# Hybrid decoder layer on one core: moved weight splits in attention, another operand order in the first gate tile of the second half, earlier loads and row sums in the merge

## The chip, the core and the metric

The kernel runs on one NeuronCore of a Trainium2 chip. The metric is the device time of one execution in microseconds (us). Of the core's engines, TensorE (PE in the profile; PEld is its weight load) multiplies matrices, VectorE (DVE) and ScalarE (ACT) work elementwise, GpSimd (POOL) stores, loads and finishes outputs, and SyncE (SP) issues most of the transfers.

## The reference

One layer over 2048 tokens of width 1024, all in float32. `z = x @ w_in + b_in` is split into the inputs of three mixers and their gates: pooling over trailing windows, attention with a forget gate (8 heads of 64), and a state-space model. Each mixer's output is multiplied by a SiLU gate, lifted to 1024 columns and weighted by a sigmoid gate; their sum goes through the output projection, and a layer norm over the residual closes.

```
scores = q @ k.T / sqrt(64) + (fcum[t] - fcum[s]), masked causally
y_b    = softmax(scores) @ v * silu(gb)
gates  = sigmoid(zg)                                # 3 x 1024 columns
merged = gates[0]*(y_a@w_up_a) + gates[1]*(y_b@w_up_b) + gates[2]*(y_c@w_up_c)
out    = layer_norm(2**0.25 * x + merged @ w_out) * ln_g + ln_b
```

## The kernel before

Every float32 product is made of three reduced-precision matmuls: each operand is split into a high part and the rest (hi, lo), and hi·hi, lo·hi and hi·lo are added up in PSUM. ACT writes the high parts (a copy that rounds), DVE the low parts (a subtraction). The kernel has three stages: the projection (to 600.8 us of the profile), attention (to about 1550 us) and the merge.

**Attention** takes the 8 heads one after the other, some 118 us each: four in phase 0, four in phase 1. The projection of the 3072 gate columns is not in the first stage but fills PE in attention: phase 0 makes it for one half of the tokens, phase 1 for the other, and at the change of phases x is loaded anew and split anew (`x_hi` on ACT, `x_lo` on DVE, L1473). In each head six tiles of gate weights are used, `w_hi` and `w_lo`, in two buffers; a tile serves two pieces of 512 tokens, and a piece is 24 matmuls of 128x512 (L1577): 8 x_lo·w_hi, then x_hi·w_hi and x_hi·w_lo in turn. Piece 0 of a head stands ahead of the first query tile in phase 0's and phase 1's "start" slot of 30 matmuls.

PE's order in a head is written out: the scores of tile 0, the transposes of v (L1594), "start", and then for each query tile t of 16: the scores of tile t+1 (L1525, L1526, into one of three `s_ps`), a slot (t, 0) of some 8 gate matmuls, at even t from 2 on the values of tiles t-2 and t-1 (L1551, into `o_ps`), and the turn of tile t (L1537: transposes of the probabilities in `s_sb` into `t_ps`). DVE's order is: the low part of v (L1480); for each t the logits of tile t+1 (L1416, L1424, L1438: they free `s_ps` and give `neg_max`), at even t the output (L1447, after ACT's `o_low` L1345), and the low part of the turned probabilities, `pt_lo` (L1497). ACT's is: Exp (L1377), gate outputs (L1339), `o_low`, `pt_hi` (L1386). The function `fill_plan` gives the slots their counts, and says in which slot a new gate weight tile is split: `split_w` on ACT (L1328) and on DVE (L1408). Tile 1 is split at "start", tiles 2, 3, 4 and 5 at t = 2, 6, 10 and 13, the next head's first at "end". On DVE the split of slot (t, 0) comes behind `pt_lo` of t, ahead of the logits of t+2.

**The merge** works on 8 blocks of 256 tokens. For each of 8 tiles d of 128 columns, PE lifts the three mixers (L2004, into `u_ps`), DVE weights them by the gate (L1933), adds the three (L1941, L1945) and splits the sum (L1886); then PE multiplies by w_out (L2016 to L2031, into `h_ps`), and DVE makes the next block's operands (`split_y`, L1671 to L1683), the residual (L1893) and row sums (L1900 to L1907); ACT and POOL (L2053, L2055) finish the rows. A PE matmul of tile d needs the `u_ps` that DVE's L1933 of tile d-2 has freed. Block 0's gate tiles, the last weight tiles of w_up and those of w_out are loaded while it runs, all through SP's queue; gate tile 0 is loaded in attention, tiles 1 and 2 as the first loads of the merge. All engines pass a barrier (L1133) between attention and merge.

Of the kernel before, what the change touches and what calls it, by code (L numbers as in the profile page):

```python
# [18 lines left out]
F32 = mybir.dt.float32  # L19
# [33 lines left out]
EARLY, EARLY_SPLIT, LATE = 3, 2, 2  # L53
# [21 lines left out]
class Kept:  # L75


    def __init__(self, nc, ctx, early_at):
# [35 lines left out]
        self.y_out = [at(f"y_out{i}", 5, [P, 2 * P], skip=4 * (2 * BANK + i * 2 * P)) for i in range(2)]  # L114
        self.ln_g = at("ln_g", 5, [P, D])
# [20 lines left out]
        self.last_y_stored, self.gate0_loaded, self.passed = sem("last_y_stored"), sem("gate_loaded0"), sem("passed")  # L136
# [949 lines left out]
def fill_plan():  # L1086
# [35 lines left out]
FILL_SHORT = (9, 6)  # L1122
FILL_START, FILL_END, FILL_TAIL, FILL_BETWEEN, FILL_LAST = 30, 16, 22, 3, 3
# [4 lines left out]
def stage_attend(nc, io, scr, kept, ident, mask, x_hi, x_lo, x_raw, gw_hi, gw_lo, gw_raw):  # L1128
# [4 lines left out]
    with ExitStack() as ctx:  # L1133
# [19 lines left out]
        row_inv = kept.spare("row_inv", 0, [P, Q_TILES], 4 * Q_TILES)  # L1153
        pt_hi = sb("pt_hi", [P, Q_TILES, 2 * P], F32R)
        pt_lo = sb("pt_lo", [P, Q_TILES, 2 * P], F32R)
        o_low = sb("o_low", [HD, 2 * P])
# [37 lines left out]
        assert nc.sbuf_base <= kept.wu_at + 4 * (KT - EARLY_SPLIT) * KT * P  # L1194
# [3 lines left out]
        def _(sp):  # L1198
# [17 lines left out]
            for phase in range(2):  # L1216
# [16 lines left out]
                for u in range(2):  # L1233
# [14 lines left out]
                    if phase == 1 and u == 0:  # L1248
# [7 lines left out]
                        sp.dma_start(kept.gate0[:], gates[0][:, :, 0:BLOCK]).then_inc(kept.gate0_loaded, 16)  # L1256
# [67 lines left out]
        def _(act):  # L1324
# [21 lines left out]

            def split_kq(loaded):
# [20 lines left out]
            def body(at, in_phase, last):  # L1368
                for b in range(2):
# [4 lines left out]
                for t in range(Q_TILES):  # L1374
# [7 lines left out]
                    for j, (n, k0, keys) in enumerate(pieces(t)):  # L1382
                        if j:
# [4 lines left out]
                                       ACT.Copy).then_inc(t_hi, 1)  # L1388
                gates(at, in_phase, "end", last)
                if last:  # L1390
                    act.wait_ge(early_loaded, 16 * EARLY)
                    for i in range(EARLY_SPLIT):
                        act.activation(kept.wu_hi[:, KT - 1 - i], kept.early_raw[:, i], ACT.Copy).then_inc(kept.wu_high, 1)
# [5 lines left out]
                low_rows(at, 7)  # L1399
                gates(at, in_phase, "tail", last)  # L1400
# [4 lines left out]
        def _(dve):  # L1405
# [46 lines left out]

            def split_kq(n2):
# [22 lines left out]
            def body(at, in_phase, last):  # L1476
                for b in range(2):
# [4 lines left out]
                for j in splits("start", last):  # L1482
                    split_w(at, j)
                dve.wait_ge(f_loaded, at(16, 16))
                logits(at, 0)
                for t in range(Q_TILES):
                    if t + 1 < Q_TILES:
                        logits(at, t + 1)
                    if t % 2 == 0 and t >= 2:
                        output(at, t // 2 - 1, last)  # L1490
# [8 lines left out]
                    for j in splits((t, 0), last):  # L1499
                        split_w(at, j)  # L1500
                for j in splits("end", last):
                    split_w(at, j)
                if last:
                    for i in range(EARLY_SPLIT):
                        dve.wait_ge(kept.wu_high, i + 1)
                        dve.tensor_tensor(kept.early_lo[i][:], kept.early_raw[:, i],
                                          kept.wu_hi[:, KT - 1 - i].bitcast(F32), ALU.subtract).then_inc(kept.wu_split, 1)
# [3 lines left out]
                output(at, 7, last)  # L1511
                for j in splits("tail", last):
                    split_w(at, j)
# [4 lines left out]
        def _(pe):  # L1518
# [40 lines left out]
            def head(at, phase, final=False):  # L1559
# [3 lines left out]
                    def fill(slot):  # L1563
                        for _ in range(fill_counts[slot]):
# [3 lines left out]
                            k, (w, x) = ((r, (gw_hi, x_lo)) if r < KT else  # L1568
                                         ((r - KT) // 2, ((gw_hi, x_hi), (gw_lo, x_hi))[(r - KT) % 2]))
# [9 lines left out]
                            if r == KT - 1:  # L1579
# [83 lines left out]
def split_y(dve, kept, b, first=False):  # L1663
# [33 lines left out]
    else:  # L1697
        product(0)
        product(3)
# [10 lines left out]
def stage_merge(nc, io, scr, kept, out):  # L1710
# [3 lines left out]
    with ExitStack() as ctx:  # L1714
# [10 lines left out]
        for i in range(EARLY + LATE, KT):  # L1725
# [19 lines left out]
        gate_loaded = [kept.gate0_loaded, *(sem(f"gate_loaded{i}") for i in range(1, RING))]  # L1745
# [9 lines left out]
                "h_var", "h_root", "h_rstd", "h_norm", "h_scaled", "h_out", "h_part", "tail", "last_stored"))  # L1755

# [11 lines left out]
        def _(sp):  # L1768
# [17 lines left out]
            load_gate(0, 1)  # L1786
            load_gate(0, 2)
# [35 lines left out]
        def _(act):  # L1823
# [24 lines left out]
            def body(b, first, last):  # L1848
                for d in range(KT):
# [5 lines left out]
                    act.activation(m_hi[:, d], gate[d % RING][:, 0], ACT.Copy, scale=0.5).then_inc(m_high, 1)  # L1855
# [16 lines left out]
        def _(dve):  # L1872
# [11 lines left out]
            def split_m(b, d):  # L1884
                dve.wait_ge(m_high, b * KT + (d + 1))
                dve.scalar_tensor_tensor(m_lo[:, d], gate[d % RING][:, 0], 0.5, m_hi[:, d].bitcast(F32), ALU.mult,  # L1886
# [38 lines left out]
            def body(b, first, last):  # L1925
                if not first:
                    residual(b - 1, 1)
                for d in range(KT):
# [3 lines left out]
                    flat = gate[d % RING][:].rearrange("p g t -> p (g t)")  # L1932
# [6 lines left out]
                    g = gate[d % RING]  # L1939
                    dve.wait_ge(weighted, b * KT + (d + 1))  # L1940
                    dve.tensor_tensor(g[:, 0], g[:, 0], g[:, 1], ALU.add).then_inc(part_sum, 1)  # L1941
                    if d:
                        split_m(b, d - 1)
# [6 lines left out]
                split_m(b, KT - 1)  # L1950
# [220 lines left out]
```

## Time and profile before

| what | value |
|---|---|
| time, median of 3 runs | 1918.37 us (1917.96 to 1920.11) |
| the profiled execution's own time | 1922.81 us |
| its span in the profile | 1921.2 us |
| its mean granted TensorE clock | 0.997 of full |
| PE busy | 1891.6 us, 98%, 10349 matmuls |
| DVE busy | 1129.9 us, 59% |
| ACT busy | 724.1 us, 38% |
| POOL busy | 443.8 us, 23% |

The profiled execution is one run; its time stands 4.4 us above the median of the runs that were timed without this look. Busy shares are means over three unlike stages. An idle time in brackets is that of the engine before the instruction, with what ended it; PE's matmuls are pipelined and their ends modelled (0.39 us for one of 512 columns), so that PE's idle time is counted from a modelled end, and what a wait costs is the distance from start to start less that of matmuls that follow each other freely.

### The profile page before, as it was taken

Reading aid. Unit: us, or ns where it says so; the run is one execution under the profiler, and the core shown is the slowest. Engines: PE = TensorE matmul, PEld = TensorE weight load, DVE = VectorE, ACT = ScalarE, POOL = GpSimd, SP = SyncE. Lnnn points to the kernel's source line nnn. Section 1 sums busy time; section 2 is a strip of 40 time slices with the busy share of each in tenths; the row PEclk is TensorE's granted clock in tenths of the full one; section 3 lists DMA queues with packets and bytes.
Section 4 is the critical chain, followed back from the end, with each engine's and each line's share of the span. In section 5 each row is a group of like instructions: output and inputs, shape, how many; then the busy total and the mean of one; then the engine's idle time right before and its main releaser. Section 6 shows DMA issues by size and latency. Waiting matters only on the chain. (4 is left out here: it accounts for less than half of the span.)

```text
span 1921.2 us, 30722 instructions
## 1 busy us (share of the span) xinstructions
PE 1891.6 (98%) x10349; PEld 1609.6 (84%) x10349; DVE 1129.9 (59%) x2370; ACT 724.1 (38%) x1106; POOL 443.8 (23%) x565
## 2 busy tenths in 40 slices
PE   9999999999999999999999999999999999999998
PEld 7888887888887888888888788888888888999997
DVE  5553226654244655646566665565656688777776
ACT  3121013021024554555555655555555542121111
POOL 2938910498000000000100001000010002222332
PEclk9999999999999999999999999999999999999999
DMA  7232225332432143251523615234162296656643
GB/s 195 68 98 88 94 103 201 62 108 103 139 122 89 56 126 81 69 136 49 147 60 89 203 50 146 62 86 119 53 151 69 98 328 188 197 169 185 184 122 99
DMA packets 111337, 230.24 MB, mean 120 GB/s; under 512 B 11544, under 2 KB 61320, under 8 KB 107640
## 3 DMA queue, kind: packets, MB, share of 16 engines
q1 hardware_dynamic: 96752, 168.69, 28.0%
q0 software_dynamic: 13920, 59.46, 11.9%
q10 hardware_dynamic: 576, 1.05, 0.1%
q8 instruction: 38, 0.62, 0.1%
q14 instruction: 51, 0.42, 0.1%
HBM read 159.29 MB, written 69.27 MB: 119 GB/s over the span
## 5 line engine op out<-in xcount | busy, mean ns | idle before, releaser
L1577 PE MATMUL g_ps<-x_hi,w_hi 128*128 128x512 f32 x768 | 306.3, 399 | 0.0
L1577 PE MATMUL g_ps<-x_hi,w_lo 128*128 128x512 f32 x768 | 306.2, 399 | 0.0
L1497 DVE TENSOR_TENSOR pt_lo<-t_ps,pt_hi 128x512 fp32r<-128x512 f32 (+2 forms) x320 | 191.9, 610 | 131.1 <-ACT pt_hi L1386 127.8
L1577 PE MATMUL g_ps<-x_lo,w_hi 128*128 128x512 f32 x768 | 224.6, 407 | 2.2 <-PEq L1613 1.2
L756 PE MATMUL tile_ps<-x_hi,w_hi 128*128 128x512 f32 x720 | 223.7, 392 | 0.1
L756 PE MATMUL tile_ps<-x_hi,w_lo 128*128 128x512 f32 x720 | 221.8, 389 | 0.0
L756 PE MATMUL tile_ps<-x_lo,w_hi 128*128 128x512 f32 x720 | 221.7, 389 | 0.0
L1386 ACT ACTIVATE pt_hi<-t_ps 128x512 fp32r<-128x512 f32 (+2 forms) x320 | 169.7, 533 | 125.6 <-PE t_ps L1537 119.8
L1285 POOL DMA_DIRECT2D mixT<-y_out x63 | 33.8, 536 | 692.6 <-DVE y_out L1447 617.3
L1537 PE MATMUL t_ps<-ident,s_sb 128*128 128x128 f32 x1088 | 173.7, 275 | 2.1 <-DVE pt_lo L1497 1.6
L1424 DVE CUSTOM_DVE_ANT_0 s_sb<-s_ps,f_row 128x512 f32<-128x512 f32 (+3 forms) x288 | 160.5, 597 | 12.6 <-PE s_ps L1526 12.6
L316 ACT ACTIVATE w_hi<-w_lo_raw 128x1024 fp32r<-128x1024 f32 x47 | 49.8, 1061 | 313.2 <-DMA w_lo_raw<-in_w_tiles 313.2
L1577 PEld LDWEIGHTS g_ps<-x_hi,w_lo 128*128 128x128 f32 x768 | 145.2, 189 | 25.4
L1577 PEld LDWEIGHTS g_ps<-x_hi,w_hi 128*128 128x128 f32 x768 | 145.5, 189 | 25.0
L1537 PEld LDWEIGHTS t_ps<-ident,s_sb 128*128 128x128 f32 x1088 | 131.1, 140 | 39.7 <-DVE pt_lo L1497 7.5
L1377 ACT ACTIVATE s_sb<-s_sb,neg_max 128x128 f32<-128x128 f32 (+15 forms) x128 | 153.4, 1198 | 15.7 <-DVE neg_max L1438 15.7
L756 PEld LDWEIGHTS tile_ps<-x_hi,w_hi 128*128 128x128 f32 x720 | 134.6, 188 | 29.4 <-issue 1.4
L756 PEld LDWEIGHTS tile_ps<-x_lo,w_hi 128*128 128x128 f32 x720 | 135.2, 188 | 28.1
L756 PEld LDWEIGHTS tile_ps<-x_hi,w_lo 128*128 128x128 f32 x720 | 135.2, 188 | 28.1
L1577 PEld LDWEIGHTS g_ps<-x_lo,w_hi 128*128 128x128 f32 x768 | 136.3, 189 | 26.0 <-DVE x_lo L1473 2.4
L2004 PE MATMUL u_ps<-y_hi,wu_hi 128*128 128x256 f32 x512 | 144.2, 282 | 5.3 <-DVE gate L1933 3.4
L2004 PE MATMUL u_ps<-y_lo,wu_hi 128*128 128x256 f32 x512 | 144.4, 282 | 0.0
(314 smaller groups left out, 3601.9 us busy)
## 6 DMA issues: line engine op xcount, KB each, us to landing
w_lo_raw<-in_w_tiles SPq DMA_DIRECT2D x95, 512.0 KB, 3.8
gateT<-g_out SPq DMA_DIRECT2D x96, 256.0 KB, 3.0
gate<-gateT SPq DMA_DIRECT2D x64, 384.0 KB, 5.3
qkvT<-zout SPq DMA_DIRECT2D x24, 512.0 KB, 3.3
x_lo_raw<-in_xT SPq DMA_DIRECT2D x20, 512.0 KB, 9.1
silT<-zout SPq DMA_DIRECT2D x16, 512.0 KB, 2.6
k_ll<-qkvT POOLq DMA_DIRECT2D x16, 512.0 KB, 7.0
q_st<-qkvT POOLq DMA_DIRECT2D x16, 512.0 KB, 8.9
```

The costliest lines, as they stand in the source:

```text
L316: act.activation(w_hi[par][:], w_raw[par][:], ACT.Copy).then_inc(w_split_hi, 1)
L756: last = pe.matmul(tile_ps[par][:, c * BANK:(c + 1) * BANK], w[par][:, k, :], x[:, k, c * BANK:(c + 1) * BANK], start=(k == 0 and j == 0), ...
L1285: pool.dma_start(scr["mixT"][bass.ds(row, HD), p * 2 * P:(p + 1) * 2 * P], y_out[p % 2]).then_inc(y_stored, 16)
L1377: act.activation(row, row, ACT.Exp, bias=neg_max[t % 2][:], accum_out=row_sum[:, t:t + 1]).then_inc(p_ready, 1)
L1386: act.activation(pt_hi[:, k0 // P:(k0 + keys) // P, (t % 2) * P:(t % 2 + 1) * P], t_ps[n % 2][:, 0:keys].rearrange("p (k q) -> p k q", q=P ...
L1424: return dve.tensor_tensor_reduce(s_sb[t % 2][:, k0 + a:k0 + b], s_ps[n % 3][:, a:b], f, 1.0, -3e38, ALU.subtract, ALU.max, mx[t % 2][:, c ...
L1497: dve.tensor_tensor(pt_lo[part], t_ps[n % 2][:, 0:keys].rearrange("p (k q) -> p k q", q=P), pt_hi[part].bitcast(F32), ALU.subtract).then_i ...
L1537: last = pe.transpose(t_ps[n % 2][:, a * P:(a + 1) * P], s_sb[t % 2][:, k0 + a * P:k0 + (a + 1) * P], ident[:])
L1577: mm = pe.matmul(g_ps[c][:], w[j % 2][:, k, :], x[:, k, c * BANK:(c + 1) * BANK], start=(r == 0), stop=(r == 3 * KT - 1))
L2004: mm = pe.matmul(u_ps[d % 2][:, n, :], w, y[:, k, :], start=(k == k0 and j == 0), stop=(k == k1 - 1 and j == 2))
```

## The change

1. In `fill_plan` tile 1 is split at a new slot "head", ahead of v's parts on ACT and on DVE; tiles 2, 3, 4 and 5 at t = 4, 8, 10 and 14. On DVE the split of slot (t, 0) now comes behind the logits of t+1, ahead of the output and `pt_lo` of t.
2. In phase 1 the two pieces of a head's first gate tile are multiplied k by k: x_lo·w_hi, x_hi·w_hi, x_hi·w_lo of each k (`fresh`).
3. At the end of attention three w_up tiles are split instead of two: the first two on ACT ahead of the "end" gate output, the third behind the last output on both engines. `o_low` is placed elsewhere.
4. SP loads block 0's gate tiles 1 and 2 inside attention, into `gate_first` (in the place of `x_t`), ahead of w_up's late tiles and the first half of w_out, once tile 14 of the last head is turned.
5. In merge block 0 the residual and the row sums of its first 128 tokens (`row_sums`) stand between `product(0)` and `product(3)` of `split_y(1)`, no longer behind it.
6. POOL's two passes over 128x1024 of `finish` are made in halves of 512 columns.

```diff
-EARLY, EARLY_SPLIT, LATE = 3, 2, 2
+EARLY, EARLY_SPLIT, LATE = 3, 3, 2
...
+        self.gate_first = {d: at(f"gate_first{d}", 4, [P, 3, BLOCK], skip=4 * (d - 1) * D) for d in (1, 2)}
...
-    splits["start"].append(1)
+    splits["head"] = [1]
...
-                later = next(a for a in slots[n + 1:] if isinstance(a, str) or a[1] == 0)
-                splits[later].append(piece // NCH + 2)
+                at = W_SPLIT_AT.get(s[0])
+                splits[(at, 0) if at else "end"].append(piece // NCH + 2)
...
+W_SPLIT_AT = {1: 4, 5: 8, 9: 10, 12: 14}
...
+                        sp.wait_ge(t_full, (HEADS - 1) * PT_USES + pieces_to(Q_TILES - 2) + 2)
+                        sp.wait_ge(g_stored[0], 16 * (T_GATE + 2 * KT + 4))
+                        for d, place in kept.gate_first.items():
+                            sp.dma_start(place[:], gates[d][:, :, 0:BLOCK]).then_inc(kept.gate_loaded[d], 16)
...
             def body(at, in_phase, last):
+                for j in splits("head", last):
+                    split_w(at, j)
                 for b in range(2):
                     dve.wait_ge(t_hi, at(PT_USES, b + 1))
...
-                for j in splits("start", last):
-                    split_w(at, j)
                 dve.wait_ge(f_loaded, at(16, 16))
                 logits(at, 0)
                 for t in range(Q_TILES):
                     if t + 1 < Q_TILES:
                         logits(at, t + 1)
+                    for j in splits((t, 0), last):
+                        split_w(at, j)
                     if t % 2 == 0 and t >= 2:
                         output(at, t // 2 - 1, last)
...
-                    for j in splits((t, 0), last):
-                        split_w(at, j)
...
+                            fresh = phase == 1 and j == 0
+                            if fresh:
+                                k, (w, x) = r // 3, ((gw_hi, x_lo), (gw_hi, x_hi), (gw_lo, x_hi))[r % 3]
+                            else:
+                                k, (w, x) = ((r, (gw_hi, x_lo)) if r < KT else
+                                             ((r - KT) // 2, ((gw_hi, x_hi), (gw_lo, x_hi))[(r - KT) % 2]))
...
-                            if phase == 1 and j == 0 and r < KT:
+                            if fresh and r % 3 == 0:
                                 pe.wait_ge(x2_split, c * KT + k + 1)
...
         product(0)
+        if between:
+            between()
         product(3)
...
-            load_gate(0, 1)
-            load_gate(0, 2)
             load_wu(EARLY + LATE)
...
+                def row_sums():
+                    residual(b, 0)
+                    moments(b, 0)
+
                 if not last:
-                    split_y(dve, kept, b + 1)
-                residual(b, 0)
-                moments(b, 0)
+                    split_y(dve, kept, b + 1, between=row_sums if first else None)
+                if not first:
+                    row_sums()
                 normalise(b, 0)
...
-                pool.tensor_tensor(x_t[m][:], x_t[m][:], ln_g[:], ALU.mult).then_inc(h_scaled, 1)
+                for half in (slice(0, BANK), slice(BANK, D)):
+                    scaled = pool.tensor_tensor(x_t[m][:, half], x_t[m][:, half], ln_g[:, half], ALU.mult)
+                scaled.then_inc(h_scaled, 1)
```

DVE in the last head around t = 2, before: `y_out` and its copy are the output of t = 2, `pt_lo` is that of t = 2, and `f_last` opens the logits of tile 4.

```order
L1447 TENSOR_TENSOR y_out_103<-o_ps,o_low 64x256
L1451 COPY y_out_103<-o_ps 16x128
L1497 TENSOR_TENSOR pt_lo<-t_ps,pt_hi 128x3x128
L1408 TENSOR_TENSOR w_lo<-w_lo_raw,w_hi 128x1024
L1416 TENSOR_TENSOR f_last<-f_row,mask 128x128
L1424 ISA s_sb_95,mx_3720<-s_ps,f_row 128x512
```

DVE at the same place in the changed kernel:

```order
L1463 TENSOR_TENSOR y_out_103<-o_ps,o_low 64x256
L1467 COPY y_out_103<-o_ps 16x128
L1520 TENSOR_TENSOR pt_lo<-t_ps,pt_hi 128x3x128
L1432 TENSOR_TENSOR f_last<-f_row,mask 128x128
L1440 ISA s_sb_95,mx_3722<-s_ps,f_row 128x512
```

And DVE of the changed kernel at t = 4, from the end of the logits of tile 5 on:

```order
L1440 ISA s_sb,mx_3723<-s_ps,f_last 128x128
L1440 ISA mx_3723 128x1
L1454 TENSOR_REDUCE neg_max_3725<-mx_3723 128x1
L1424 TENSOR_TENSOR w_lo<-w_lo_raw,w_hi 128x1024
L1463 TENSOR_TENSOR y_out_104<-o_ps,o_low 64x256
L1520 TENSOR_TENSOR pt_lo<-t_ps,pt_hi 128x4x128
```

The split left the place between `pt_lo` and the next logits, and stands between logits and an output two tiles later.

PE at the head of the loop over phase 1's heads, before (the transposes of v, then the "start" slot):

```order
L1594 MATMUL t_ps<-ident,vT 128x64 x16
L1573 ISA
L1574 ISA
L1577 MATMUL g_ps<-x_lo,w_hi 128x512 x8
L1577 MATMUL g_ps<-x_hi,w_hi 128x512
L1577 MATMUL g_ps<-x_hi,w_lo 128x512
```

PE there in the changed kernel:

```order
L1619 MATMUL t_ps<-ident,vT 128x64 x16
L1598 ISA
L1599 ISA
L1602 MATMUL g_ps<-x_lo,w_hi 128x512
L1602 MATMUL g_ps<-x_hi,w_hi 128x512
L1602 MATMUL g_ps<-x_hi,w_lo 128x512
L1602 MATMUL g_ps<-x_lo,w_hi 128x512
L1602 MATMUL g_ps<-x_hi,w_hi 128x512
```

The eight x_lo matmuls no longer stand together; each is followed by the two x_hi matmuls of the same k.

DVE at the end of merge block 0, before (`mix` and `sil` are those of the next block; `x_t_96` is the residual of block 0's first rows):

```order
L1874 TENSOR_TENSOR wo_lo<-wo_raw,wo_hi 128x1024 x5
L1679 TENSOR_TENSOR mix_83<-mix_83,sil_87 128x512
L1679 TENSOR_TENSOR mix_86<-mix_86,sil_90 128x512
L1683 TENSOR_TENSOR y_lo<-mix_83,y_hi 128x512
L1683 TENSOR_TENSOR y_lo<-mix_86,y_hi 128x512
L1671 TENSOR_TENSOR sil_88<-sil_88,y_lo 128x512
L1671 TENSOR_TENSOR sil_89<-sil_89,y_lo 128x512
L1679 TENSOR_TENSOR mix_84<-mix_84,sil_88 128x512
L1679 TENSOR_TENSOR mix_85<-mix_85,sil_89 128x512
L1683 TENSOR_TENSOR y_lo<-mix_84,y_hi 128x512
L1683 TENSOR_TENSOR y_lo<-mix_85,y_hi 128x512
L1893 SCALAR_TENSOR_TENSOR x_t_96<-x_t_96,h_ps 128x1024
```

DVE there in the changed kernel:

```order
L1903 TENSOR_TENSOR wo_lo<-wo_raw,wo_hi 128x1024 x5
L1704 TENSOR_TENSOR mix_83<-mix_83,sil_87 128x512
L1922 SCALAR_TENSOR_TENSOR x_t_96<-x_t_96,h_ps 128x1024
L1929 BN_STATS stats<-x_t_96 128x6 x2
L1933 BN_AGGR mean_var<-stats 128x2
L1936 TENSOR_SCALAR mean_var<-mean_var 128x1
L1704 TENSOR_TENSOR mix_86<-mix_86,sil_90 128x512
L1708 TENSOR_TENSOR y_lo<-mix_83,y_hi 128x512
```

The residual and its row sums moved up by ten instructions, to behind the first product.

## Rows read from the trace of the kernel before

**Rows 1.** PE's waits by line and releaser: total us, times, longest us.
```profile
PE s_ps L1525 <- DVE mx L1424: 6.8, 16, 0.7
PE u_ps L2004 <- DVE gate L1933: 3.4, 3, 2.0
PE u_ps L2004 <- PEq L1133: 1.9, 1, 1.9
PE t_ps L1537 <- DVE pt_lo L1497: 1.6, 5, 0.6
```

**Rows 2.** Timeline, last head, t = 2: start us, us, engine, line, [idle before <-releaser].
```profile
1452.03 1.21 DVE L1408 TENSOR_TENSOR w_lo<-w_lo_raw,w_hi 128x1024 fp32r<-128x1024 f32 x1
1453.09 0.39 PE L1526 MATMUL s_ps<-k_ll,q_st 128*128 128x512 f32 x1
1454.11 0.39 PE L1525 MATMUL s_ps<-k_hh,q_st 128*128 128x256 f32 x1 [0.63 <-DVE mx L1424]
```

**Rows 3.** Timeline, last head, t = 13 and 14: ACT, DVE and PE.
```profile
1514.38 1.06 ACT L1328 ACTIVATE w_hi<-w_lo_raw 128x1024 fp32r<-128x1024 f32 x1 [1.73 <-DMA w_lo_raw<-in_w_tiles]
...
1519.06 1.22 DVE L1408 TENSOR_TENSOR w_lo<-w_lo_raw,w_hi 128x1024 fp32r<-128x1024 f32 x1
...
1521.14 0.50 PE L1525 MATMUL s_ps<-k_hh,q_st 128*128 128x512 f32 x1 [0.36 <-DVE mx L1424]
```

**Rows 4.** Timeline, last head, t = 4: ACT's and DVE's idle time before the output.
```profile
1457.36 0.38 ACT L1345 ACTIVATE o_low<-o_ps 64x256 f32<-64x256 f32 x1 [1.95 <-PE o_ps L1551]
...
1458.27 0.42 DVE L1447 TENSOR_TENSOR y_out<-o_ps,o_low 64x256 f32<-64x256 f32 x1 [1.79 <-ACT o_low L1345]
```

**Rows 5.** Timeline of PE, a head of phase 0: last "start" matmul and first turn.
```profile
731.20 0.39 PE L1577 MATMUL g_ps<-x_hi,w_hi 128*128 128x512 f32 x1
731.67 0.33 PE L1537 MATMUL t_ps<-ident,s_sb 128*128 128x128 f32 x1
```

**Rows 6.** Timeline, first head of phase 1: DVE, PE and ACT up to the first turn.
```profile
1073.48 9.72 DVE L1473 TENSOR_TENSOR x_lo<-x_lo_raw,x_hi 128x512 fp32r<-128x512 f32 x16 [2.58 <-ACT x_hi L1366]
...
1074.32 4.92 PE L1577 MATMUL g_ps<-x_lo,w_hi 128*128 128x512 f32 x8 [0.92 <-DVE x_lo L1473]
...
1084.29 1.53 PE L1577 MATMUL g_ps<-x_lo,w_hi 128*128 128x512 f32 x6
...
1089.78 0.27 PE L1537 MATMUL t_ps<-ident,s_sb 128*128 128x128 f32 x1
...
1083.07 1.06 ACT L1328 ACTIVATE w_hi<-w_lo_raw 128x1024 fp32r<-128x1024 f32 x1 [0.24 <-DMA w_lo_raw<-in_w_tiles]
...
1086.75 0.19 ACT L1377 ACTIVATION_READ_ACCUMULATOR s_sb<-s_sb,neg_max 128x1 f32 x1
```

**Rows 7.** Busy us of engines by stretch, then granted clock, DMA share, GB/s.
```profile
1075.60:1079.00 3.40, 3.40 (x6) 1.67 (x7) 3.40 (x7) 3.40 (x7) 0.80 (x1) 0.51 1.05 391
...
1546.00:1558.00 12.00, 10.12 (x78) 9.61 (x77) 9.08 (x14) 6.26 (x9) 1.38 (x2) 1.00 1.02 336
```

**Rows 8.** Timeline of DVE, merge block 0: the weighting of tile 3.
```profile
1564.52 0.95 DVE L1933 SCALAR_TENSOR_TENSOR gate<-gate,u_ps 128x768 f32<-128x768 f32 x1 [1.41 <-DMA gate<-gateT]
```

**Rows 9.** Timeline, end of merge block 0 and start of block 1: DVE, PE, POOL.
```profile
1587.44 0.63 PE L2031 MATMUL h_ps<-wo_hi,m_hi 128*128 128x512 f32 x2
...
1589.90 0.69 DVE L1679 TENSOR_TENSOR mix<-mix,sil 128x512 f32<-128x512 f32 x1 [2.48 <-DMA sil<-silT]
...
1593.31 1.29 DVE L1671 TENSOR_TENSOR sil<-sil,y_lo 128x512 f32<-128x512 f32 x2 [1.32 <-DMA y_lo<-invT]
...
1597.12 1.22 DVE L1893 SCALAR_TENSOR_TENSOR x_t<-x_t,h_ps 128x1024 f32<-128x1024 f32 x1
...
1600.04 0.15 DVE L1907 TENSOR_SCALAR mean_var<-mean_var 128x1 f32<-128x1 f32 x1
...
1602.95 2.39 POOL L2053 TENSOR_TENSOR x_t<-x_t,ln_g 128x1024 f32<-128x1024 f32 x1 [24.94 <-ACT x_t L1846]
...
1608.07 0.94 DVE L1933 SCALAR_TENSOR_TENSOR gate<-gate,u_ps 128x768 f32<-128x768 f32 x1
```

More of the change, by code:

```diff
@@ L135, in __init__ @@
         self.g_stored = [sem(f"g_stored{i}") for i in range(NCH)]
-        self.last_y_stored, self.gate0_loaded, self.passed = sem("last_y_stored"), sem("gate_loaded0"), sem("passed")
+        self.last_y_stored, self.passed = sem("last_y_stored"), sem("passed")
+        self.gate_loaded = [sem(f"gate_loaded{i}") for i in range(3)]
 def stage_project(nc, io, scr, kept, ident, x_hi, x_lo, x_raw, w_hi, w_lo, w_raw):
@@ L1388, in body @@
                                        ACT.Copy).then_inc(t_hi, 1)
+                if last:
+                    act.wait_ge(early_loaded, 16 * EARLY)
+                    for i in range(EARLY_SPLIT - 1):
+                        high_wu(i)
                 gates(at, in_phase, "end", last)
                 if last:
-                    act.wait_ge(early_loaded, 16 * EARLY)
-                    for i in range(EARLY_SPLIT):
-                        act.activation(kept.wu_hi[:, KT - 1 - i], kept.early_raw[:, i], ACT.Copy).then_inc(kept.wu_high, 1)
                     for g in range(YG):
@@ L1399, in body @@
                 low_rows(at, 7)
+                if last:
+                    high_wu(EARLY_SPLIT - 1)
                 gates(at, in_phase, "tail", last)
@@ L1476, in body @@
             def body(at, in_phase, last):
+                for j in splits("head", last):
+                    split_w(at, j)
                 for b in range(2):
@@ L1503, in body @@
                 if last:
[L1504 to L1507, printed above, removed]
+                    for i in range(EARLY_SPLIT - 1):
+                        low_wu(i)
                     split_y(dve, kept, 0, True)
@@ L1511, in body @@
                 output(at, 7, last)
+                if last:
+                    low_wu(EARLY_SPLIT - 1)
                 for j in splits("tail", last):
@@ L1660, with split_y @@
 Y_ORDER = (0, 3, 1, 2)
-def split_y(dve, kept, b, first=False):
+def split_y(dve, kept, b, first=False, between=None):
     order = range(YG) if first else Y_ORDER
@@ L1744, in stage_merge @@
         wu_loaded = [sem(f"wu_loaded{i}") for i in range(EARLY + LATE, KT)]
-        gate_loaded = [kept.gate0_loaded, *(sem(f"gate_loaded{i}") for i in range(1, RING))]
+        gate_loaded = [*kept.gate_loaded, *(sem(f"gate_loaded{i}") for i in range(3, RING))]
         mix_loaded, prod, y_high, y_split = kept.mix_loaded, kept.prod, kept.y_high, kept.y_split
@@ L1755, in stage_merge, with gate_of @@
                 "h_var", "h_root", "h_rstd", "h_norm", "h_scaled", "h_out", "h_part", "tail", "last_stored"))
+        def gate_of(first, d):
+            return kept.gate_first[d] if first and d in kept.gate_first else gate[d % RING]
         def blocks(eng, body):
@@ L1854, in body @@
                     act.wait_ge(merged, b * KT + (d + 1))
-                    act.activation(m_hi[:, d], gate[d % RING][:, 0], ACT.Copy, scale=0.5).then_inc(m_high, 1)
+                    act.activation(m_hi[:, d], gate_of(first, d)[:, 0], ACT.Copy, scale=0.5).then_inc(m_high, 1)
                     if first and d + EARLY + 1 < KT:
@@ L1882, in low_wu, with split_m @@
                 low(wu_lo[i][:], wu_raw[i], wu_hi[:, KT - 1 - i], wu_split)
[L1884 removed]
+            def split_m(b, first, d):
                 dve.wait_ge(m_high, b * KT + (d + 1))
[L1886 removed]
+                dve.scalar_tensor_tensor(m_lo[:, d], gate_of(first, d)[:, 0], 0.5, m_hi[:, d].bitcast(F32), ALU.mult,
                                          ALU.subtract).then_inc(m_split, 1)
@@ L1930, in body @@
                     dve.wait_ge(gate_loaded[d % RING], b * 32 + 16 * (d // RING + 1))
-                    flat = gate[d % RING][:].rearrange("p g t -> p (g t)")
+                    flat = gate_of(first, d)[:].rearrange("p g t -> p (g t)")
                     dve.scalar_tensor_tensor(flat, flat, 1.0, u_ps[d % 2][:, 0:3].rearrange("p g t -> p (g t)"),
@@ L1938, in body @@
                         normalise(b - 1, 1)
-                    g = gate[d % RING]
+                    g = gate_of(first, d)
                     dve.wait_ge(weighted, b * KT + (d + 1))
@@ L1942, in body @@
                     if d:
-                        split_m(b, d - 1)
+                        split_m(b, first, d - 1)
                     dve.wait_ge(part_sum, b * KT + (d + 1))
@@ L1949, in body @@
                         low_wo(d + EARLY - KT)
-                split_m(b, KT - 1)
+                split_m(b, first, KT - 1)
                 if first:
```

22 lines of the change are left out of this document (15 added, 7 removed).

## The prediction

> **What bounds the kernel now.** I began with the busy shares (PE 98% of the span) and so read only what makes PE wait. The view of PE's waits by releaser [rows 1] names four groups that the diff touches: 6.8 us at the scores L1525, which wait until DVE's logits free `s_ps` (16 times, twice a head); 1.6 us at the turns, for `pt_lo`; 3.4 us at the merge's lifts, for DVE's gate weighting; 1.9 us at the barrier. That view counts too little: idle time runs from a matmul's modelled end. At t = 2 of the last head L1526 starts at 1453.09 and the next L1525 at 1454.11, 1.02 us apart, with 0.63 called idle [rows 2]. Unhindered matmuls follow each other in 0.228 us (six in 1.53 us, the last of them 0.39 long [rows 6]). The wait cost 0.79, so each counted wait hides 0.16 more. Some waits are too short to be counted at all: at the first turn of a head of phase 0 the start lies 0.47 us after the last gate matmul [rows 5], 0.24 over the pace.
>
> I make the sum against the profiled execution's 1922.81 us, which is 4.4 above the median of the runs, 1918.37; the forecast takes that off again. No change can be told from one within 0.2%, 3.8 us.
>
> **Moved splits.** Before, DVE's `w_lo` of 1.21 us stands between `pt_lo` of t = 2 and the logits of tile 4 [rows 2]. PE comes for an `s_ps` that these logits have yet to free, and waits 0.79. The split gone from there, the logits start 1.21 us earlier, more than the wait. The same at t = 13: `w_lo` runs 1519.06 to 1520.28 and PE waits 0.36 for the logits behind it [rows 3]; 0.36 + 0.16 is less than 1.22. On ACT the split of t = 13 sits in front of `pt_hi`, and starts only after 1.73 us of waiting for its weights [rows 3]; that delays `pt_hi`, so `pt_lo`, so PE's turn: the 5 counted waits for `pt_lo` [rows 1]. The sum: 6.8 + 16 x 0.16 = 9.4, and 1.6 + 5 x 0.16 = 2.4. For the head's first split, ahead of v's parts instead of behind them, DVE reaches its first logits earlier by what it used to spend behind v: in phase 0 that frees 4 x 0.24 = 1.0 us. Together **12.8 us**.
>
> What covers the splits in their new places? On both engines they now stand in front of the even tiles' output, where DVE and ACT wait for PE's values anyway: at t = 4, 1.79 us on DVE and 1.95 on ACT [rows 4], against splits of 1.22 and 1.06. The weights have come by then, since they are asked for as early as before and used two tiles later. If this cover were gone, all that is queued behind the split would be late: `o_low`, the output, `pt_lo` and the values of the next even tile. DVE's split also waits for ACT's, which ends about 1.06 after the Exp; with 1.06 + 1.22 = 2.28 in a chain against 1.79, `pt_lo` might be 0.5 us late at t = 4. Between that bound and nothing I take nothing, because PE's turn then starts behind a slot of gate matmuls, and ACT, whose split ends first, has its own cover.
>
> **First gate tile of phase 1.** At the change of phases DVE makes 16 `x_lo` in 9.72 us, one each 0.61 us [rows 6]. PE takes eight x_lo matmuls at that pace (4.92 us), and only then the sixteen others; the piece lasts from 1074.32 to 1084.29, 9.97 us, where 24 x 0.228 = 5.5 would do. In the middle of it the granted clock fell to 0.51, the lower of its two levels (1.2 GHz of 2.4) [rows 7]: PE had been given one matmul per `x_lo` for some time. In the new order each `x_lo` brings 3 x 0.228 = 0.68 us of work, a little over DVE's pace, so PE is busy throughout. It would reach the first turn at 1089.78 - 4.5 = 1085.3. But that turn needs the first Exp, which ended at 1086.94 [rows 6]. Worse, the head's split now goes first: DVE is done with `x_lo` at 1083.20, but `w_hi` ends on ACT at 1084.13, having waited for its weights [rows 6]. DVE stands still for 0.93 us, the same work follows, and the Exp ends at 1087.87. The turn gains 1089.78 - 1087.87 = **1.9 us** and no more, and PE gets a new wait of 2.6 us in front of it. The bounds: 0.9 more if the split did not delay; if the clock falls again, a loss (below). In the other heads of phase 1 x is old, and the order of 24 matmuls on ready operands costs nothing.
>
> **End of attention and start of the merge.** Splitting two w_up tiles earlier and a third behind the last output shortens DVE's way to the barrier; what PE can gain there is at most the 1.9 us of [rows 1]. The first two gates go into SP's queue earlier, behind a new wait for the turn of tile 14. Behind that wait stand the late w_up tiles and w_out's half, all for the merge; nothing of attention waits for them. But the transfers are what sets block 0: between 1546 and 1558 the DMA engines are busy all the time (share 1.02 [rows 7]), and the gate of d = 3 comes so late that DVE waits 1.41 us for it [rows 8], PE behind DVE. The bytes ahead of this gate are the same, only in another order. So PE starts the merge earlier and waits longer at d = 5. I take **0** of a possible 1.9.
>
> **Row sums and POOL's halves.** The longest counted wait at the lifts, 2.0 us [rows 1], falls at the start of block 1, where DVE's weighting at 1608.07 (0.94 long, to 1609.01) frees `u_ps` [rows 9]; it costs 2.0 + 0.16. Ahead of it DVE runs residual and row sums from 1597.12 to 1600.19, 3.07 us [rows 9]. Now they run behind the first product, where DVE idles 2.48 us up to 1589.90 for a transfer. `h_ps` of the first rows is ready at 1587.44, when PE goes on to the other rows, so the sums end at 1590.5 and push the next product by 0.6; the transfer after it leaves 1.32 us of slack at 1593.31 [rows 9]. The weighting ends at about 1605.9, and PE wants it at 1609.01 - 2.16 = 1606.85. **2.2 us** gained, with 0.9 to spare. POOL's passes of 2.39 us [rows 9] become two of about 1.2. What the second instruction costs no row of POOL shows; by DVE's nearest rows, 0.69 for 512 columns and 1.22 for 1024 [rows 9], it is 2 x 0.69 - 1.22 = 0.16 a pass, and the other bound is nothing. POOL idled 24.94 us ahead of this pass, which covers either, so I count 0.
>
> **The sum**: 12.8 + 1.9 + 0 + 2.2 = 16.9; 1922.81 - 16.9 = 1905.9; less 4.4: **1901.5 us**.
>
> **The rivals.**
> - The clock falls in the new 2.6 us wait at the first turn of phase 1. For it: it fell here before, when PE was fed slowly; against it: PE is busy up to the wait, and the wait is shorter than the slow feeding was. The low level lasted from about 1075.6 to 1082.5, two windows of which [rows 7] shows one, and in 6.9 us at half rate 3.4 are lost: 1901.5 + 3.4 = 1904.9. Chance 0.20.
> - The Trainium skill ("TensorE: Matmul & The Clock Gate", part 1) says that the throttled level is the default and that activity lifts it. This trace agrees as far as the fall to 0.51 under slow feeding goes.
> - The transfers come earlier as well: the barrier's 1.9 stay, and the two other counted waits at the lifts, 3.4 - 2.0 + 2 x 0.16 = 1.7, go: 1901.5 - 3.6 = 1897.9. For it: two gates are no longer issued after the barrier; against it: the share of 1.02. Chance 0.15.
> - Half of the 12.8 us comes back as waits for `pt_lo`, by the chain of 2.28 us against 1.79: 1907.9. Chance 0.12.
> - The edits do nothing that lasts, because PE waits for the next thing in each place: 1918. Chance 0.06.
> - Slower: the splits are not covered at t = 4, 8 and 14. These are 3 x 8 = 24 splits of 1.22 us, 29 us if each falls on PE's path: 1901.5 + 29 = 1931. It decides for slower once a split costs over (16.9 + 3.8) / 24 = 0.86 us, that is, more than two thirds of it uncovered. Against it: 1.79 and 1.95 us of idle time at t = 4. Chance 0.05.
>
> The forecast itself has 0.42. The range, 1896.5 to 1909, takes in the clock, the transfers and the halved gain, and leaves out the last two. Faster by over 0.2% (below 1914.5) are all but the last two: 0.89; same 0.06; slower 0.05.
>
> **What would show it.** In the profile after: PE's waits for the logits at the scores gone or below 1 us in all, and none for `pt_lo` at t = 13; PE's x_hi and x_lo matmuls in turn at 0.23 us behind the change of phases at full clock, then one wait of 2 to 3 us for the first turn; merge start earlier, and the waits at d = 5 and 6 grown by about as much; no wait at the start of block 1. The forecast is wrong if new waits for `pt_lo` or `o_ps` stand at t = 4, 8 or 14, if the clock is 0.5 behind 1088, or if the lifts still wait for the weighting in block 1.

## The result, and the profile after

The changed kernel takes 1900.19 us (median of 4 runs, 1899.45 to 1903.94), the kernel before 1919.02 beside it; ratio 0.9906, 95% interval 0.9889 to 0.9923. The forecast was 1901.5 (1896.5 to 1909). The first profiled execution of the changed kernel took 1903.94 us, 18.9 less than that of before; it was the slowest of the four. A second one, taken later (after_again below), took 1901.08.

PE's waits after, from the view of waits (total us, times, longest us), to be set against [rows 1]:

```profile
PE t_ps L1558 <- ACT s_sb L1390: 3.7, 1, 3.7
...
PE u_ps L2037 <- DVE gate L1962: 1.9, 1, 1.9
...
PE u_ps L2037 <- PEq L1136: 0.8, 1, 0.8
```

The 16 waits for the logits and the 5 for `pt_lo` are gone; one new wait of 3.7 us stands in attention, at the first turn of phase 1.

To see where the time went, I cut each profile at four PE starts: the first gate matmul of attention, that of phase 1, the first turn of phase 1, and the merge's first lift. The lengths between them, in us:

| kernel | phase 0 | to first turn | to merge | merge |
|---|---|---|---|---|
| before | 473.55 | 15.46 | 460.63 | 370.83 |
| changed, first profile | 464.65 | 14.89 | 453.04 | 369.14 |
| changed, second profile | 464.73 | 13.67 | 451.38 | 369.11 |
| splits_only | 464.65 | 15.22 | 452.47 | 371.35 |
| old_order | 464.65 | 14.74 | 451.38 | 367.99 |
| head_late | 464.65 | 11.62 | 451.37 | 368.46 |
| old_slots | 469.39 | 12.76 | 457.35 | 368.43 |
| sums_back | 464.72 | 13.33 | 451.41 | 369.70 |
| pool_whole | 464.78 | 12.76 | 451.50 | 368.10 |
| gates_back | 464.65 | 12.85 | 451.34 | 368.59 |
| wo_late | 464.73 | 12.99 | 451.44 | 368.18 |
| wo_spread | 464.72 | 11.62 | 451.43 | 376.85 |

Phase 0 gained 8.9 us and repeats to 0.15 us wherever the splits stand in their new slots. The stretch to the merge then repeats too (451.34 to 451.50), except in the first profile and in splits_only, which keeps the old barrier. The merge scatters by a microsecond between kernels that do not differ there. Set against each other start by start, they differ only in PE's waits at d = 5 and 6 of block 0: 1.89 and 0.04 us in the second profile, 0.28 and 0.52 in old_order.

PE in the last head, timeline after, at the places of [rows 2] and [rows 3] (in the changed kernel the two score lines are L1546 and L1547):

```profile
1439.10 0.39 PE L1547 MATMUL s_ps<-k_ll,q_st 128*128 128x512 f32 x1
1439.33 0.28 PE L1546 MATMUL s_ps<-k_hh,q_st 128*128 128x256 f32 x1
...
1505.10 0.40 PE L1546 MATMUL s_ps<-k_hh,q_st 128*128 128x512 f32 x1
1505.34 0.40 PE L1547 MATMUL s_ps<-k_ll,q_st 128*128 128x512 f32 x1
```

The first two starts were 1.02 us apart before and are 0.23 apart now. The second pair shows what the forecast did not count. Before, the first of the two started at 1521.14 behind a wait [rows 3], and the second is this row of the same timeline of before:

```profile
1521.47 0.39 PE L1526 MATMUL s_ps<-k_ll,q_st 128*128 128x512 f32 x1
```

Behind the wait PE's next start came 0.33 us later, where it is 0.24 without one.

The first head of phase 1, timeline after, DVE, ACT and PE, against [rows 6]:

```profile
1064.44 9.92 DVE L1494 TENSOR_TENSOR x_lo<-x_lo_raw,x_hi 128x512 fp32r<-128x512 f32 x16 [2.58 <-ACT x_hi L1377]
1076.21 1.23 DVE L1424 TENSOR_TENSOR w_lo<-w_lo_raw,w_hi 128x1024 fp32r<-128x1024 f32 x1 [1.85 <-ACT w_hi L1336]
1077.35 1.28 DVE L1503 TENSOR_TENSOR v_st<-t_ps,v_st 128x512 fp32r<-128x512 f32 x2
...
1075.12 1.06 ACT L1336 ACTIVATE w_hi<-w_lo_raw 128x1024 fp32r<-128x1024 f32 x1 [1.56 <-DMA w_lo_raw<-in_w_tiles]
...
1076.08 0.39 PE L1602 MATMUL g_ps<-x_hi,w_hi 128*128 128x512 f32 x1
1080.17 0.36 PE L1558 MATMUL t_ps<-ident,s_sb 128*128 128x128 f32 x1 [3.70 <-ACT s_sb L1390]
```

PE's gate matmuls now end at 1076.3, 11.0 us after the first. But the split stands ahead of v's low part: its weights come late, DVE is idle 1.85 us, and PE waits. The clock by stretch (busy us of engines, then granted clock, DMA share, GB/s):

```profile
1076.30:1080.10 3.80, 0.17 (x1) 0.00 (x0) 3.57 (x11) 1.92 (x5) 0.00 (x0) 1.00 0.18 69
1080.10:1083.70 3.60, 3.53 (x10) 2.98 (x11) 1.68 (x10) 1.45 (x4) 0.00 (x0) 0.53 0.01 2
```

Behind the idle 3.7 us the granted clock is 0.53, close to the lower level; ten matmuls where seventeen would fit.

The merge's block 0 after (PE and DVE), against [rows 8] and [rows 9]:

```profile
1533.21 0.36 PE L2037 MATMUL u_ps<-y_hi,wu_hi 128*128 128x256 f32 x1 [0.84 <-PEq L1136]
...
1547.38 1.23 DVE L1903 TENSOR_TENSOR wu_lo<-wu_lo_raw,wu_hi 128x1024 fp32r<-128x1024 f32 x1 [2.92 <-ACT wu_hi L1858]
...
1549.61 0.35 PE L2037 MATMUL u_ps<-y_hi,wu_hi 128*128 128x256 f32 x1 [1.93 <-DVE gate L1962]
...
1571.09 1.22 DVE L1922 SCALAR_TENSOR_TENSOR x_t<-x_t,h_ps 128x1024 f32<-128x1024 f32 x1 [0.23 <-PE h_ps L2054]
```

The barrier costs about 1.0 us less (0.84 against 1.9 [rows 1]), and PE then waits 1.93 at d = 5. Before, it waited 0.75 there and 0.60 at d = 6:

```profile
1565.62 0.35 PE L2004 MATMUL u_ps<-y_hi,wu_hi 128*128 128x256 f32 x1 [0.75 <-DVE gate L1933]
...
1569.30 0.36 PE L2004 MATMUL u_ps<-y_hi,wu_hi 128*128 128x256 f32 x1 [0.60 <-DVE gate L1933]
```

The residual is now done by 1572.3, and block 1 starts without a wait.

### The profile page after: what moved, and what is told of

It reads as the page before. It is cut to its first block and busy times, and to the rows that moved or that the text cites. A ratio compares the mean times of both kernels' runs of the same rounds, so it can differ in the third digit from the quotient of the medians.

```text
span 1902.3 us, 30753 instructions
## 1 busy us (share of the span) xinstructions
PE 1881.2 (99%) x10349; PEld 1612.1 (85%) x10349; DVE 1123.5 (59%) x2370; ACT 722.4 (38%) x1106; POOL 450.6 (24%) x595
## 5 line engine op out<-in xcount | busy, mean ns | idle before, releaser
L1602 PE MATMUL g_ps<-x_lo,w_hi 128*128 128x512 f32 x768 | 231.5, 405 | 2.1 <-PEq L1638 1.2
L1390 ACT ACTIVATE s_sb<-s_sb,neg_max 128x128 f32<-128x128 f32 (+15 forms) x128 | 153.3, 1198 | 12.8 <-DVE neg_max L1454 12.8
```

The lines of the kernel that those rows point to most:

```text
L1390: act.activation(row, row, ACT.Exp, bias=neg_max[t % 2][:], accum_out=row_sum[:, t:t + 1]).then_inc(p_ready, 1)
```

## The experiments

Each run is set against the kernel before; the ratio's interval is about +-0.0017 in all of them.

**splits_only**: the kernel before with part 1 of the change alone, of which the core is

```diff
-                splits[later].append(piece // NCH + 2)
+                splits[(at, 0) if at else "end"].append(piece // NCH + 2)
...
+                    for j in splits((t, 0), last):          # DVE, behind logits(at, t + 1)
+                        split_w(at, j)
```

> The kernel before with the moved splits alone (slots, DVE's place for them, and the split at the head). Theory A: the splits carry the gain. All of PE's waits for the logits and for pt_lo go, and each wait costs its distance from start to start plus a slow restart; the profile after gained 16.8 us in attention outside the change of phases. The change of phases stays as before (15.5 us from the first gate matmul to the first turn, then full clock). Own time of the profiled run about 18 us under that of before times nothing else: 1906 +- 2, ratio 0.991. Rival B: the splits give the 12.8 us of the forecast, and the other 4 come from other parts: 1910, ratio 0.993.

1904.27 us, ratio 0.9914. Theory A holds: phase 0 is 464.65 us, as in the full change, and the stretch to the merge is shorter than before by 460.63 - 452.47 = 8.2 us. The splits carry some nine tenths of the gain (0.0086 of 0.0094 in ratio), and what the profiles gained beyond the forecast's 12.8 us belongs to them. The merge keeps its wait for the weighting at block 1, the longer of two in the view of PE's waits:

```profile
PE u_ps L2007 <- DVE gate L1936: 1.7, 2, 1.2
```

Its 371.35 us of merge have another part. The first lift came at 1532.58 behind a barrier wait of 1.89 us, and the granted clock then fell:

```profile
1533.20:1536.80 3.60, 3.60 (x19) 3.60 (x19) 1.23 (x1) 1.21 (x2) 1.01 (x2) 0.53 0.92 283
```

Fifteen matmuls there started 0.09 to 0.10 us further apart than those of before, 1.4 us in all. In the profile of before the clock stayed at 1.00 behind the same wait (1.88 us).

**old_slots**: new place on DVE, old slots.

```diff
-W_SPLIT_AT = {1: 4, 5: 8, 9: 10, 12: 14}
+W_SPLIT_AT = {1: 2, 5: 6, 9: 10, 12: 13}
```

> The changed kernel with the slots of before for tiles 2, 3 and 5 (t = 2, 6 and 13), but with DVE's new place for a split, ahead of the output and pt_lo. Theory A: the slot and the place are needed together. At t = 13 there is no output to wait for, and the split, which waits for its weights, now holds pt_lo: PE waits 1 to 2 us for pt_lo in each head, while the waits for the logits stay gone; 8 to 16 us slower than the changed kernel, 1908 to 1916. Rival B: DVE's place alone did it, the slots are of no account: as the changed kernel, 1900 +- 2.

1910.30 us, ratio 0.9946: theory A, at its lower end (the waits are 0.9 us each, where it had 1 to 2). Of PE's waits:

```profile
PE t_ps L1558 <- DVE pt_lo L1520: 7.4, 8, 1.0
```

And DVE at t = 13 of the last head:

```profile
1506.41 1.22 DVE L1424 TENSOR_TENSOR w_lo<-w_lo_raw,w_hi 128x1024 fp32r<-128x1024 f32 x1 [0.37 <-ACT w_hi L1336]
1507.55 1.28 DVE L1520 TENSOR_TENSOR pt_lo<-t_ps,pt_hi 128x512 fp32r<-128x512 f32 x2
```

Without an output to wait for, `w_lo` holds `pt_lo` in all 8 heads. DVE's new place takes the logits' waits away, the slot takes away those for `pt_lo`.

**old_order**: the changed kernel with the old matmul order.

```diff
-                            fresh = phase == 1 and j == 0
+                            fresh = False
...
-                            if fresh and r % 3 == 0:
+                            if phase == 1 and j == 0 and r < KT:
                                 pe.wait_ge(x2_split, c * KT + k + 1)
```

> The changed kernel with the matmul order of before in the first gate tile of phase 1. Theory A: the order k by k gives nothing, because PE then waits for the first turn and the clock falls behind that wait. So without it the first turn stands 15.5 us after the first gate matmul instead of 14.9, the clock is low before it and not behind it, no wait of 3.7 us, and the time is within 1 us of the changed kernel. Rival B: the order is worth the forecast's 1.9 us, and this run is 2 us slower than the changed kernel.

1902.06 us (1901.16 to 1902.60), ratio 0.9907. The changed kernel's two sets of runs have medians of 1900.19 and 1900.60 and ratios of 0.9906 and 0.9898: by the medians this run is 1.5 to 1.9 us slower, by the ratios 0.2 to 1.7, which the intervals do not tell from nothing. The profiles tell more. The first turn stands 14.74 us after the first gate matmul, against 12.76 to 13.67 in six of the seven profiles with the new order and the head's split in front; so B, the forecast's 1.9, is nearer, and theory A was drawn from the first profile (14.89) alone. Part of what the order gives is clock: in all three profiles with the old order (before, splits_only and this one) the granted clock is at its lower level for 3.4 to 6.9 us inside the first gate tile, in none of the eleven with the new one. The new order without the head's split in front is head_late; the old order without it was not run.

**head_late**: the head's split behind v's parts on ACT, and behind the logits of tile 0 on DVE.

```diff
             def body(at, in_phase, last):          # DVE
-                for j in splits("head", last):
-                    split_w(at, j)
                 for b in range(2):
...
                 logits(at, 0)
+                for j in splits("head", last):
+                    split_w(at, j)
```

> The changed kernel with the head's split behind v's parts on ACT, and on DVE behind v's parts and the logits of tile 0. Theory A: the wait of 3.7 us at the first turn of phase 1 comes from the split in front, which waits for its weights and holds v's low part, the logits and the Exp. Here the first turn stands about 12 us after the first gate matmul instead of 14.9, the wait is under 1.2 us, the clock stays full, and the time is 3 to 4.6 us under that of the changed kernel. Rival B: the turn is held by x_lo on DVE or by the transfers in any case; the wait stays over 3 us and the time equal.

1898.97 us, ratio 0.9891. DVE and PE there:

```profile
1074.29 1.28 DVE L1501 TENSOR_TENSOR v_st<-t_ps,v_st 128x512 fp32r<-128x512 f32 x2
...
1077.10 0.32 PE L1558 MATMUL t_ps<-ident,s_sb 128*128 128x128 f32 x1 [0.41 <-ACT s_sb L1390]
```

v's low part follows `x_lo` at once, the turn comes 11.62 us after the first gate matmul, 3.3 earlier than in the first profile, the wait is 0.41 and the clock stays full. Theory A holds for the place. The time fell by less than 3 us, since the first profile of the changed kernel was not typical; hence the next two.

**after_again** and **head_late_again**: the changed kernel and head_late once more, on the same chip.

> The changed kernel once more, for a second profile and on the same chip as the next run. Theory A: the wait of 3.7 us and the low clock behind it in the first profile were a late transfer of that execution (the head's weights landed 9.8 us after the first gate matmul, in other kernels 8 us); here the first turn stands 12.7 to 13.4 us after the first gate matmul, the wait is 1.5 to 2.3 us and the clock does not fall. Rival B: the long wait and the low clock belong to this kernel, and are there again.

> The changed kernel with the head's split behind v's parts on ACT and behind the logits of tile 0 on DVE, once more, beside the changed kernel. Theory A: the first turn 11.6 us after the first gate matmul again; 1.2 to 1.7 us under the changed kernel where that one's weights land in time, more where not. Rival B: the earlier difference of 1.2 us between the medians was chance; the medians agree within 0.5 us.

1900.60 us (1899.74 to 1901.39) and 1898.88 us (1898.14 to 1899.61). ACT and PE of after_again:

```profile
1073.97 1.06 ACT L1336 ACTIVATE w_hi<-w_lo_raw 128x1024 fp32r<-128x1024 f32 x1 [1.67 <-DMA w_lo_raw<-in_w_tiles]
...
1079.02 0.33 PE L1558 MATMUL t_ps<-ident,s_sb 128*128 128x128 f32 x1 [2.46 <-ACT s_sb L1390]
```

The stretch behind this wait, with the granted clock behind the busy times:

```profile
1079.00:1082.60 3.60, 3.58 (x17) 3.06 (x18) 1.56 (x10) 1.39 (x4) 0.00 (x0) 1.00 0.14 51
```

The wait is 2.46 us, a little longer than I expected, and the clock stays at 1.00. `w_hi` starts 8.6 us after the first gate matmul (1065.35), 9.8 in the first profile: the split in front makes the turn as late as a transfer happens to be. The two sets of runs do not overlap; head_late is the faster by 1.7 us.

**sums_back** and **pool_whole**: part 5 undone, and part 6 undone.

```diff
-                    split_y(dve, kept, b + 1, between=row_sums if first else None)
-                if not first:
-                    row_sums()
+                    split_y(dve, kept, b + 1)
+                row_sums()
...
-                for half in (slice(0, BANK), slice(BANK, D)):
+                for half in (slice(0, D),):
```

> The changed kernel with the residual and row sums of block 0 behind the next block's products again, as before; POOL's halves stay. Theory A: the halves alone shorten DVE's two adds beside POOL (1.89 and 2.48 us before, 1.54 and 1.40 in the changed kernel), 1.4 of the 2.2 us; a wait of about 0.8 us for the weighting comes back at the start of block 1, and the merge is 0.8 us longer. Rival B: only the row sums count, and the wait of 2.0 us is back.

> The changed kernel with POOL's passes whole again; the row sums stay in their new place. Theory A: the row sums alone take the wait away with 0.9 us to spare, as the forecast had it, so no wait at the start of block 1 and the same time. Rival B: both are needed; DVE's adds take 1.9 and 2.5 us again, and a wait of 0.5 to 1 us is left.

1900.66 and 1899.96 us, ratios 0.9895 and 0.9898. In neither is there a wait at the start of block 1, in one profile each; with neither edit it was 2.0 us in before and 1.2 in splits_only. For sums_back both theories are wrong: the halves alone are enough. Its merge is 0.6 us longer than the changed kernel's (369.70), all of it in the wait at d = 5. For pool_whole theory A holds. DVE's adds beside POOL in sums_back:

```profile
1583.57 0.65 DVE L1970 TENSOR_TENSOR gate<-gate 128x256 f32<-128x256 f32 x1
1584.26 1.39 DVE L1974 TENSOR_TENSOR gate<-gate 128x256 f32<-128x256 f32 x1
```

In pool_whole the add and the next one, and the POOL pass beside the first:

```profile
1581.33 2.51 DVE L1970 TENSOR_TENSOR gate<-gate 128x256 f32<-128x256 f32 x1
1583.87 0.42 DVE L1974 TENSOR_TENSOR gate<-gate 128x256 f32<-128x256 f32 x1
...
1581.17 2.38 POOL L2091 TENSOR_TENSOR x_t<-x_t,ln_b 128x1024 f32<-128x1024 f32 x1
```

With whole passes the add, begun 0.16 us after POOL's pass, ends at 1583.84, 0.29 after it; the next one, with POOL done, takes 0.42. With halves an add takes 1.39 us at most in sums_back, 1.54 in the changed kernel. The Trainium skill ("SBUF — State Buffer", section "SBUF: two separate sides") has the port that the two engines share as an exclusive lock for a whole instruction, which these rows agree with.

**gates_back**: part 4 undone.

```diff
-                        for d, place in kept.gate_first.items():
-                            sp.dma_start(place[:], gates[d][:, :, 0:BLOCK]).then_inc(kept.gate_loaded[d], 16)
...
+            load_gate(0, 1)
+            load_gate(0, 2)
             load_wu(EARLY + LATE)
```

> The changed kernel with block 0's gate tiles 1 and 2 loaded at the start of the merge again; the third w_up split stays in attention. Theory A: PE's barrier wait is shorter (0.8 us, not 1.9) because of the earlier splits alone, and the gates' place in the queue does not matter, since the same bytes stand ahead of gate tile 3: the merge starts as early, waits as long at d = 5, and the time is that of the changed kernel within 1 us. Rival B: with the gates behind the barrier the queue runs dry or the first tiles wait for their gates: the merge is 1.5 us or more longer.

1900.61 us, ratio 0.9905, the barrier wait 0.8 us and the merge 368.59: theory A. The wait at d = 5 is gone, but one of 0.83 us stands at d = 3 in its place, rival B's sign without its price. Part 4 gave nothing that shows. The shorter barrier is put down to part 3, the only other part at that place; no run undoes part 3 by itself.

**wo_late**, **both_late** and **wo_spread**: w_out's first half behind the last w_up tiles; the same with head_late; and with head_late, pair by pair behind gate tiles 4 to 7.

```diff
-                        if phase == 1 and u == 1 and c == 0:
-
-                            sp.wait_ge(x_lo_used, 2 * NCH * T_GATE - NCH + 1)
-                            load_wo(sp, kept, io["w_out"], 0)
...
+            load_wo(sp, kept, io["w_out"], 0)               # wo_late, behind load_wu
...
+                            load_wo(sp, kept, io["w_out"], 0, (d,))         # wo_spread, in the loop over d
```

> The changed kernel with the first half of w_out (2 MB) loaded in the merge, behind block 0's gate tile 3 and the last w_up tiles, no longer in attention ahead of them. Theory A: the wait at d = 5 of block 0 (1.9 us in the changed kernel) is set by the bytes ahead of w_up's tile 5 and gate tile 3; 2 MB are about 6 us of transfers, both land that much earlier, the wait is gone and the merge is 1.5 to 2.1 us shorter. Rival B: DVE's own 3.1 us a tile or PE's restart sets it; the wait or its like stays and the time is equal, or a new wait for w_out eats the gain.

> The changed kernel with both: the head's split behind the logits of tile 0, and w_out's first half behind the last w_up tiles. Theory A: the two gains are in different stages and add up, some 3 us and 1.5 to 2 us: ratio to before 0.988 to 0.9885. Rival B: the second is eaten by later waits, and the time is that of the head's split alone, 0.989.

> The kernel with the head's split behind the logits of tile 0, and the first half of w_out loaded pair by pair in block 0, each pair behind gate tiles 4 to 7 and with its second half. Theory A: what PE waits for in block 0 is whichever load comes latest in the queue; moved behind w_up's tiles w_out held gate tile 4 (landed at 1547.54, a wait of 1.2 us at d = 6), so behind gate tile 4 it holds nothing until h: no wait over 0.4 us at d = 5 and 6, the merge 1.2 to 2 us shorter than with the head's split alone (368.5 us), 1897.5 us. Rival B: DVE's 3.13 us a tile and the last pairs of w_out set the end of block 0, a wait for wo_lo of 1 us or more appears before h, and the time is that of the head's split alone, 1899.

1900.16, 1898.86 and 1904.09 us, ratios 0.9898, 0.9890 and 0.9918. PE's wait in block 0 of wo_late, from the timeline:

```profile
1548.73 0.36 PE L2034 MATMUL u_ps<-y_hi,wu_hi 128*128 128x256 f32 x1 [1.19 <-DVE gate L1959]
```

And the longest of wo_spread:

```profile
1565.56 1.19 PE L2046 MATMUL h_ps<-wo_hi,m_hi 128*128 128x512 f32 x2 [5.33 <-ACT wo_hi L1859]
```

In wo_late the wait at d = 5 went and came back at d = 6, now for gate tile 4, which landed at 1547.54 behind w_out: rival B, and B again in both_late. In wo_spread w_out itself came late, and the merge grew by 8.4 us: B's wait for w_out came, but the time is 5 us over B's 1899. Part of it is clock: from 1564.0 to 1570.9 the granted clock was 0.51, and PE's matmuls there, 0.43 us apart instead of 0.23, lost some 2.4 us. So moving these loads gave nothing in wo_late and cost in wo_spread. That block 0 ends when its bytes have come, whatever their order, is not shown.

## Why the prediction was right

Total and sign were right. The steps, measured by the stages (second profile, where the first was disturbed by the late transfer):

- **Moved splits, 12.8 us forecast: 17.1 measured** (8.9 in phase 0, 8.2 behind the first turn of phase 1). The mechanism was right, and the covers at t = 4, 8 and 14 held: no wait for the output or `pt_lo` appears there. PE's order in phase 0 is the same before and after, so its 2678 matmuls can be set against each other start by start. They part at a few places in each head alone, all of them named here, and so they do in phase 1 behind the first turn (but for 0.2 us at one turn of its first head). My prices were right for what I counted: the 16 waits for the logits cost 9.4 us, as forecast, the first turns of phase 0 0.9 (forecast 1.0), and the waits at the turns 3.1 (forecast 2.4; three of the eight were too short for the view). The term that was mis-sized is what the view of waits does not count, which I put at nothing except at the first turns. The start right behind each of these waits came another 0.05 to 0.11 us late, 2.3 us in all; and at t = 10 of each head, where `w_lo` stood ahead of the logits too, two starts came 0.07 and 0.10 us late with no idle time to show it, 1.4 us in all.
- **First gate tile, 1.9 forecast: 15.46 - 13.67 = 1.8** in the second profile, 0.6 in the first, up to 2.7 in other kernels. The cap by the Exp and the new wait (2.6 forecast, 2.46 and 3.70 found) were right. That the head's split costs something here was right too, 0.93 us of idle DVE forecast against 0.83 and 1.85; its whole price, which I had at 0.9, was too small: against head_late it delays the turn by 1.1 to 3.3 us. The rival of the falling clock came true once, in the first profile, at half its price: 453.04 - 451.38 = 1.7 us. In the six other profiles with this wait, all shorter, the clock stayed full.
- **End of attention, 0 forecast**: PE leaves the barrier 1.0 us sooner, of which the wait at d = 5 takes back 0.6 us, start by start, in the changed kernel (1.13 more at d = 5, 0.56 less at d = 6); 0.4 is left. So only part comes back, where I had all of it. That the order of the first gates does not matter was right, by gates_back; that the bytes alone decide is not shown.
- **Row sums and halves, 2.2 forecast**: 2.3 measured at the start of block 1, start by start; the merge is 1.7 us shorter, which is this less those 0.6. I gave POOL's halves nothing; either edit alone would have done.

These add up to 21.7 us between the first profile of before and the second of after, 4.8 more than my sum. That the time still came out as forecast has a second reason: I took off 4.4 us for the slow execution that was profiled, as though its profile of after would be as slow. The first one was (3.75 us over its median), the second was not (0.5). Behind its first stage, which is as long as in the other profiles (600.8 us), the profiled execution of before is later than the second profile at the places above alone, so what it lost against its own median should lie in the size of these waits, the low clock of the first gate tile among them. Which of them stays open; there is one profile of before. By the medians the change gained 18.8 us, 1.9 more than my sum. So two errors of about 4 us, in the late starts that I did not count and in the step from the profile to the median, cancelled: that the total came within 1.3 us of the median is luck.

## What to carry to other kernels

Put work that two engines must do beside the critical one where both already wait for it: the new place on DVE with the old slots gave half of the gain. Price a wait from start to start of the waiting engine's instructions, add the late start behind it, and look for late starts where the view of waits shows none: here they were a fifth of what the splits gave. Work whose input comes from a transfer goes behind what the critical engine needs next: the head's split in front of v's parts held the first turn of phase 1 back by 1.1 to 3.3 us, and with the split moved behind them the kernel takes 1898.9 us.

## What the runs showed of the hardware

Behind a wait PE's next pair started 0.33 us apart instead of 0.24. The clock fell to 0.53 behind an idle 3.70 us and stayed at 1.00 behind one of 2.46; but it also fell behind one of 1.89 in splits_only and not behind the same one in before (1.88), so the length of one wait does not tell. The same transfer let its reader start 8.6 or 9.8 us after the same PE start in two executions of one kernel. And a DVE add of 0.42 us took 2.51 beside a whole POOL pass, 1.39 and 1.54 beside halves.
